# The first loads of a decoder step: smaller pieces, two queues, vectors later

### What does this kernel compute?

```python
def rms_norm(x, w):
    y = x * lax.rsqrt(jnp.mean(x * x, axis=-1, keepdims=True) + RMS_EPS)
    return y * w
xn = rms_norm(x, norm_w)          # norm_w: norm_mix_w, 1024 values
z  = xn @ w_in                    # q, k, v, GLU value ua, GLU gate ub, gates ga, gb
u  = ua * jax.nn.sigmoid(ub)      # then a causal depthwise convolution, width 31
```

### Which lines change?

The norm's weight also becomes an input of its own, `mixw` (4 KB), loaded by ScalarE's queue ahead of x. x comes in four pieces of two tiles (162 KB each) in place of two of four: three on ScalarE's queue, the last on SyncE's. The first weights come in pieces of 128, 128 and 256 KB in place of 256 and 256. `vec` (144 KB) moves from the head of SyncE's queue to behind chunk 2 (the third chunk). `allmean` is no longer loaded (64 KB) but written by GpSimd. VectorE multiplies x by `mixw`, and waits for `vec` behind that, ahead of the fold.

```diff
+        for i in range(2):
+            f = slice(i * 256, (i + 1) * 256)
+            sp.dma_start(raw[0][:, f], a["weights"][0, :, f]).then_inc(s_half[i], 16)
+        sp.dma_start(xg[:, 6:8, :], a["xg"][:, 6:8, :]).then_inc(s_xg[3], 16)
+        sp.dma_start(raw[0][:, 512:1024], a["weights"][0, :, 512:1024]).then_inc(s_raw[0], 16)
+        for n in range(1, 3):
+            load_chunk(n)
         sp.dma_start(vec[:, :, :], a["vecs"]).then_inc(s_vec, 16)
-        sp.dma_start(raw[0][:, 0:512], a["weights"][0, :, 0:512]).then_inc(s_half, 16)
-        sp.dma_start(raw[0][:, 512:1024], a["weights"][0, :, 512:1024]).then_inc(s_raw[0], 16)
-        sp.dma_start(allmean[:, :], a["allmean"]).then_inc(s_const, 16)
-        for n in range(1, 4):
-            load_chunk(n)
+        load_chunk(3)
         sp.dma_start(us[:, :, :], a["state"]).then_inc(s_state, 16)
...
+        G.memset(allmean[:, :], 1.0 / D).then_inc(s_const, 1)
         G.memset(xhi[:, :, :, MS:MP].bitcast(F32), 0.0)
...
-                if u == 0 and k in (0, 4):
-                    pe.wait_ge(s_raw[0] if k else s_half, 16)
+                if u == 0 and k in (0, 2, 4):
+                    pe.wait_ge((s_half + [s_raw[0]])[k // 2], 16)
...
-        for x in range(2):
-            k = slice(x * KT // 2, (x + 1) * KT // 2)
+        act.dma_start(mixw[:, :], a["mixw"]).then_inc(s_mix, 16)
+        for x in range(3):
+            k = slice(2 * x, 2 * x + 2)
             act.dma_start(xg[:, k, :], a["xg"][:, k, :]).then_inc(s_xg[x], 16)
         act.preload_act_table_set("natural_log_exp_and_others")
-        for x in range(2):
-            k = slice(x * KT // 2, (x + 1) * KT // 2)
+        for x in range(4):
+            k = slice(2 * x, 2 * x + 2)
             act.wait_ge(s_xg[x], 16)
             last = A.activation(gsq[:, k, :], xg[:, k, :], ACT.Square)
         last.then_inc(s_xsq, 1)
...
+        dve.wait_ge(s_mix, 16)
+        for k in range(KT):
+            if k % 2 == 0:
+                dve.wait_ge(s_xg[k // 2], 16)
+            V.tensor_scalar(xw[:, k, :], xg[:, k, :], mixw[:, k:k + 1], None, ALU.mult).then_inc(s_xw, 1)
         dve.wait_ge(s_vec, 16)
-        for k in range(KT):
-            if k % 4 == 0:
-                dve.wait_ge(s_xg[k // 4], 16)
-            V.tensor_scalar(xw[:, k, :], xg[:, k, :], vec[:, k, V_MIX:V_MIX + 1], None, ALU.mult).then_inc(s_xw, 1)
         dve.wait_ge(s_xsq, 1)
         V.tensor_tensor(gsq[:, 0:4, :], gsq[:, 0:4, :], gsq[:, 4:8, :], ALU.add)
         dve.drain()
         V.tensor_tensor(gsq[:, 0:2, :], gsq[:, 0:2, :], gsq[:, 2:4, :], ALU.add).then_inc(s_xfold, 1)
```

More of the change, by code:

```diff
@@ L191, in build @@
     vec = perm("vec", [P, KT, NVEC])
+    mixw = perm("mixw", [P, KT])
     qkw = perm("qkw", [P, 2])
@@ L268, in sem @@
         return ctx.enter_context(nc.semaphore(name))
-    s_vec, s_const, s_qkw, s_state, s_res, s_cached, s_mask, s_half = (
-        sem(n) for n in ("s_vec", "s_const", "s_qkw", "s_state", "s_res", "s_cached", "s_mask", "s_half"))
-    s_xg = [sem(f"s_xg{i}") for i in range(2)]
+    s_vec, s_const, s_qkw, s_state, s_res, s_cached, s_mask, s_mix = (
+        sem(n) for n in ("s_vec", "s_const", "s_qkw", "s_state", "s_res", "s_cached", "s_mask", "s_mix"))
+    s_half = [sem(f"s_half{i}") for i in range(2)]
+    s_xg = [sem(f"s_xg{i}") for i in range(4)]
     s_xst = [sem(f"s_xst{i}") for i in range(NX)]
@@ L460, in x_mean @@
             if i == 0:
-                pe.wait_ge(s_const, 16)
+                pe.wait_ge(s_const, 1)
             if i >= 2:
@@ L1137, in constants @@
     r = np.arange(P)
-    out = {"ident": np.eye(P), "headmean": (r[:, None] // HD == r[None, :] // HD) / HD, "allmean": np.full((P, P), 1.0 / D)}
+    out = {"ident": np.eye(P), "headmean": (r[:, None] // HD == r[None, :] // HD) / HD}
     out = {k: v.astype(np.float32) for k, v in out.items()}
@@ L1200 @@
     shared["vecs"] = np.ascontiguousarray(rows.reshape(NVEC, KT, P).transpose(2, 1, 0))
+    shared["mixw"] = np.ascontiguousarray(given["norm_mix_w"][0].reshape(KT, P).T)
     shared["qkw"] = np.ascontiguousarray(np.stack([np.concatenate([given[n][0]] * 2) for n in ("q_norm_w", "k_norm_w")], 1))
```

### Where does the old version spend its time?

The page is one execution under the profiler, slowest core; times in us unless marked ns, Lnnn a source line. Parts: engine busy times, 40 slices in busy tenths (PEclk is TensorE's granted clock), DMA queues, the critical chain, the costliest instruction groups (busy, mean ns, idle before and its releaser), DMA issues.

```text
span 386.9 us, 7539 instructions; the slowest of 8 cores (381.7 to 386.9 us)
## 1 busy us (share of the span) xinstructions
PE 367.2 (95%) x3074; PEld 354.4 (92%) x3074; DVE 189.0 (49%) x521; ACT 107.1 (28%) x213; POOL 16.2 (4%) x19
## 2 busy tenths in 40 slices
PE   0999995969999999999999999999999999999997
PEld 0999994969999999999989798999999999999997
DVE  1328998698899997888043141422222222210000
ACT  2301365536644434331149131113000000000000
POOL 0000400060030000000000000000000000000000
PEclk9999998889999999999999999999999999999999
DMA  7999997804897263030199935587888898988950
GB/s 192 309 339 340 310 327 246 280 8 174 272 310 196 83 213 137 1 119 3 7 292 307 368 117 165 188 270 250 291 288 292 295 293 288 288 266 286 304 165 14
DMA packets 24265, 86.00 MB, mean 222 GB/s; under 512 B 2948, under 2 KB 5124, under 8 KB 23832
## 3 DMA queue, kind: packets, MB, share of 16 engines
q1 hardware_dynamic: 23944, 84.87, 68.0%
q10 hardware_dynamic: 288, 0.66, 0.7%
HBM read 83.92 MB, written 7.08 MB: 235 GB/s over the span
## 4 chain that ended last, share of the span: by engine, by line
PE 83%; issue 7%; DVE 5%; DMA 2%; DVEq 1%; POOLq 1%; POOL 1%; SPq 0%
PE ps L546 51%; PE ps L499 4%; PE ps L500 4%; PE ps L501 4%; PE ps L516 3%; PE ps L517 3%; PE ps L518 3%; DVE conv L965 2%; DMA raw<-weights 2%; PE ps L476 1%; PE ps L578 1%; PE ps L598 1%; PE ps L466 1%; PE ps L614 1%; DVE ht L1028 1%
## 5 line engine op out<-in xcount | busy, mean ns | idle before, releaser
L965 DVE SCALAR_TENSOR_TENSOR conv<-ubuf,vec,conv 128x128 f32<-128x128 f32 x240 | 80.8, 388 | 5.0 <-issue 0.5
L546 PE MATMUL ps<-nx,raw 128*128 128x132 f32 x704 | 79.5, 276 | 0.0
L546 PEld LDWEIGHTS ps<-nx,raw 128*128 128x128 f32 x704 | 79.4, 190 | 0.0
L546 PE MATMUL ps<-xw,raw 128*128 128x162 f32 x256 | 37.5, 309 | 9.1 <-DMA raw<-weights 9.1
L546 PEld LDWEIGHTS ps<-xw,raw 128*128 128x128 f32 x256 | 37.1, 197 | 9.1 <-DMA raw<-weights 9.1
L546 PE MATMUL ps<-xn,raw 128*128 128x132 f32 x352 | 41.8, 277 | 0.0
L546 PEld LDWEIGHTS ps<-xn,raw 128*128 128x128 f32 x352 | 40.6, 190 | 0.9 <-issue 0.8
L546 PE MATMUL ps<-ax,raw 128*128 128x132 f32 x352 | 39.8, 276 | 0.0
L546 PEld LDWEIGHTS ps<-ax,raw 128*128 128x128 f32 x352 | 39.7, 190 | 0.0
L516 PE MATMUL ps<-xhi,whi 128*128 128x344 f32 (+3 forms) x96 | 33.1, 345 | 3.6 <-DVE wlo L909 3.6
L499 PE MATMUL ps<-whi,xhi 128*128 128x256 f32 (+1 forms) x120 | 34.8, 290 | 0.0
(11 more groups left out here) (171 smaller groups left out, 455.4 us busy)
## 6 DMA issues: line engine op xcount, KB each, us to landing
raw<-weights SPq DMA_DIRECT2D x127, 512.0 KB, 5.5
kvs<-cache SPq DMA_DIRECT2D x7, 584.0 KB, 6.6
xs<-x SPq DMA_DIRECT2D x4, 896.0 KB, 9.8
raw<-weights SPq DMA_DIRECT2D x8, 384.0 KB, 4.4
kcT<-kcT SPq DMA_DIRECT2D x1, 1152.0 KB, 11.9
vc<-vc SPq DMA_DIRECT2D x1, 1152.0 KB, 14.6
kvs<-cache SPq DMA_DIRECT2D x1, 1016.0 KB, 18.2
xg<-xg ACTq DMA_DIRECT2D x2, 324.0 KB, 6.6
```

Source lines behind the costliest of these rows:

```text
L546: mm = T.matmul(bank(u), raw[n % NRAW][:, o:o + P], x[:, k, :], start=k == 0, stop=k == nk - 1)
L965: V.scalar_tensor_tensor(dst, src, w, dst, ALU.mult, ALU.add)
```

### How fast was the old version?

| what | value |
|---|---|
| time, median of 3 runs | 390.07 us (390.0 to 390.2) |
| the profiled execution | 388.7 us; span of its slowest core 386.9 us |
| TensorE busy | 367.2 us, 95% of the span |
| VectorE busy | 189.0 us, 49% |
| ScalarE busy | 107.1 us, 28% |
| `xw` first written by VectorE | 5.88 us from the span's start |
| longest wait of TensorE | 9.1 us, for the first weights |

### Did it help?

The kernel now needs 0.84% more time.

The changed kernel takes 393.49 us (median), the kernel before 390.03 us beside it: a ratio of 1.0084, 95% interval 1.0065 to 1.0104. It is slower by about 3.4 us; 1.55 us was forecast. The profiled execution took 393.64 us, and its slowest core, core 5, has a span of 391.8 us.

A forecast was written before the change was run, and what follows sets the result against it. TensorE's in-order chain through the mean was taken to bound the kernel, with no slack on TensorE before 31 us. 390.07 + 0.95 (later mean) + 0.6 (slow restart) gave about 391.6 us, range 389.0 to 393.4.

The forecast's parts named there:

- The earlier first matmul: Start of TensorE: smaller first pieces let it start near 6 us instead of 9.12; unit 0 may end near 11.
- Term one, the later mean: Mean of squares behind unit 0: its fold waits for vec, landing near 12.7 us; mean at 14.1, not 13.15; +0.95 us.
- Term two, the slow restart: TensorE behind the pause before the mean: slow start may be paid again, up to 2 us; a third counted, 0.6.
- The other side: Before the mean: vec lands before about 11 us, chain moves 2 us forward, 388 us; faster by over 0.2%: chance 0.2.

The follow-up runs named there:

- the kernel with fillers: The changed kernel plus twelve extra matmuls, products thrown away, within unit 0 and ahead of the mean: 391.7 us, ratio 1.0039 to the kernel before.

### Why was the prediction right in direction and wrong in size?

**The main cause.** The mean of squares stands behind unit 0 in TensorE's program, and its input now waits for vec, which is loaded behind chunk 2. With VectorE's wait for vec moved behind the fold, and all else of the change kept, the kernel took 389.78 us beside 389.82 of the kernel before: the whole loss of 3.4 us hangs on this wait. It costs twice: the mean starts 1.8 us later, and TensorE, which pauses ahead of it, works slowly for some us behind it, which takes 1.9 us more: by core it made 18 to 25 instructions in the 5 us from the mean on, where it had made 32 to 39 before. The prediction named both, the second only as a possibility.

**The earlier first matmul.** It said that TensorE would start near 6 us, and that unit 0 might end near 11. The start came at 5.8 to 8.5 us by core. The end of unit 0 came at 11.4 us on core 0, but at 13.6 on core 5 and 14.5 on core 1 (before: 12.0 to 14.2); on the mean of the cores it moved only from 13.0 to 12.7. The last piece of x landed later (it was taken at 9.85 us on the mean of the cores, before at 9.03), and the matmuls ran at the slow pace (2.50 us for the last 8 instructions of unit 0 on core 5). It was right to book no gain for it: even with the wait for vec out of the way the time was that of before.

**Term one, the later mean: undersized.** It forecast the mean at 14.1 instead of 13.15 us, +0.95. Measured on the mean of the cores it went from 12.8 to 14.6, +1.8. Two parts of the term were off. The reckoning took the kernel before from its one slowest core, 0.35 us later than the mean of the cores. And it took vec's landing from the bytes ahead of it at 352 GB/s, 12.7 us; VectorE, which waited for it, began the fold at 13.1 us on the mean of the cores (13.5 on the slowest), and the mean followed 0.5 us later than the 14.1 forecast.

**Term two, the slow restart: the step that failed.** The prediction held that TensorE's slow start, put at up to 2 us from the earlier trace rows (4.20 us for unit 0, less 2.1 for its 16 instructions at the later pace), might be paid again after a pause of 3 us ahead of the mean, and counted a third of it, 0.6. That it comes back after a pause was the author's estimate: these rows show the first start alone. The pause was shorter, 1.1 to 2.9 us by core, and yet a cost near the whole 2 us came, 1.9 on the mean of the cores, and some of it on every core. From the mean's start to the last matmul of the first projection the cores needed 33.8 us before and 35.7 after on the mean, +1.9 (by core 33.5 to 34.4 before, 35.2 to 36.6 after). Core 0's granted clock was 0.53 in the 3 us from the mean on, and core 5 made 20 instructions in 5 us where it made 39 before. The picture of a second start fits only two of the eight cores, 0 and 4: their instructions had come down to some 300 ns by the end of unit 0, and took some 476 ns again behind the pause. On the other six the first slow phase had not ended when TensorE paused: the second half of unit 0 on core 5 still took 2.50 us for 8 instructions, against 1.27 us at full pace in the kernel with fillers. There one slow phase, drawn out by the gaps in unit 0 and the pause, is what fits the traces; on core 5 it lasted to 20.9 us, at a granted clock of 1.00 throughout. With twelve extra matmuls that kept TensorE at work through the gaps and for a part of the pause, seven of the eight cores were back at 33.6 or 33.7 us, while the core on which vec came late stood for 2.8 us and needed 35.2; that kernel took 391.7 us, although its mean started 0.8 us later. And the kernel before with nothing but a late fold went to 394.33 us: its mean moved by 3.4 us, the end of the projection by 5.1; there unit 0 had run without a gap, 16 instructions in 4.13 us on core 5, and that core came back from a pause of 3 us at a granted clock of 0.51. On core 0 of the changed kernel, which had stood for 2.6 us, the clock was 0.53 from 14.00 to 17.00 us, and 1.00 from 20.00 us on, while it worked without a gap.

**The sum.** 1.8 + 1.9 = 3.7 us at the end of the projection on the mean of the cores, 3.4 us in the time of the slowest. The forecast had 0.95 + 0.6 = 1.55, less than half of it. The range ended at 393.4, just short of 393.49. The step to mend is the weight given to the restart: the trace of the kernel before showed unit 0 starting at half pace behind 9.12 us of standing still (260 ns to an instruction, 134 later), and a pause ahead of the mean was forecast by the prediction itself. A cost that follows from the forecast belongs in the likeliest case, not at a third.

**The other side**, vec landing before 11 us and the chain moving forward by 2 us, did not come about: the fold of the squares ended between 13.9 and 15.5 us, by core.

**After the first projection** the slowest core neither gains nor loses. From its last matmul of the projection to its end it needs 340.2 us before and 340.2 after, and 339.3, 339.3 and 340.7 in the kernels with the wait moved, with the extra matmuls and with the late fold. The other cores do differ there: on the mean of the eight the stretch went from 338.4 to 339.4 us, and the granted clock between 50 and 95 us was 0.89 to 1.00 before and 0.89 to 0.92 after. What moved it was not tested. It did not set the time: with the wait moved the mean was 339.1 and the kernel still took 389.78 us.

### What carries over to other kernels?

When a load is moved back, look for every wait on it, and not only for the first use of its data: here the taps need vec over 20 us later (the first at 35.23 us on core 5, where the fold began at 13.49), but VectorE's wait for it stood ahead of the fold. A stall of TensorE early in a kernel can cost its length and then a slow phase, here 1.9 us more on the mean of the cores, and 1.7 in the kernel before with a late fold; and a first instruction that was followed by gaps was worth little. Here the first instruction came 1.6 us earlier on the mean of the cores, and with the wait moved the time was that of before: the last piece of x came later, not earlier.

### What did the runs show of the hardware?

- The record of the granted clock does not show the first slow phase. On core 5 of the changed kernel it is 1.00 from 7.7 to 20.9 us, while the instructions come at half pace (20 in 5 us, then 37 in the next 5). Core 0 of the same execution shows 0.53 after its stall. The number of instructions in windows of one length shows both.
- Two pauses of like length had different outcomes. In the kernel with fillers TensorE had reached its full pace (14 instructions in 2.09 us); one core then stood for 1.5 us and went on at that pace (21 instructions in 3 us), another stood for 2.8 us and came back at 0.50 (11 in 3 us). In the changed kernel core 5 was still slow when it stopped, stood for 1.4 us, and stayed slow for 6 us more. Each is one core of one execution; whether it is always so, these runs do not say.
- x in four pieces over two queues was complete later than x in two pieces over one: VectorE took the last piece at 9.0 us on the mean of the cores before, and at 9.85 and 10.0 us in two executions with the changed loads. Whether the pieces or their order does it was not tried.
